# MLP, second product: one addition to the residual for both output tiles of an item

### What does this kernel compute?

```python
h = rms_norm(x, norm_mlp)
x = x + jnp.square(jax.nn.relu(h @ w_ff1)) @ w_ff2
```

### Which lines change?

One VectorE instruction, over two neighbouring banks and two neighbouring tiles of the residual, takes the place of the two additions of an item. It runs at the place where the second of the two ran. For this the banks are dealt anew, so that the two banks of every f2 item lie side by side with the lower one for j = 0: X in banks 0 and 2 (was 0 and 1), W in 1 (was 4), F2 in 3 and 4 (was 2 and 3); the last mean goes to bank 3. TensorE's waits on `f2_added` for either tile are now for the joint addition two items back, and one wait on `alo_ready` at the start of a group moves from the second tile to ahead of the first.

```diff
-        A_BANK, G_BANK, O_BANK, MEAN = 0, 4, 2, 2
-        X_BANK, W_BANK, Y_BANK, F2_BANK, A12_BANK, A22_BANK = 0, 4, 5, 2, 6, 7
+        A_BANK, G_BANK, O_BANK, MEAN, LAST_MEAN = 0, 4, 2, 2, 3
+        X_BANK, W_BANK, Y_BANK, F2_BANK, A12_BANK, A22_BANK = (0, 2), 1, 5, 3, 6, 7
...
         def f2_bank(sb, d, j):
 
-            aside = (W_BANK, X_BANK + (last_pair(sb) + 1) % 2)[j]
+            aside = sorted((W_BANK, X_BANK[(last_pair(sb) + 1) % 2]))[j]
             return F2_BANK + j if (d + sb) % 2 else aside
...
-                last_in_bank[bank] = last_in_cell[cell] = 2 * i + j + 1
+                last_in_bank[bank] = last_in_cell[cell] = 2 * i + 2
...
-            def evict(t, j):
+            def evict(t):
 
                 it, i = feed.items[t], feed.f2_before[t]
-                m, c = cell_of(it, j)
-                if it.n == 0 and it.d == 0 and j == 0:
+                m, c = cell_of(it, 0)
+                if it.n == 0 and it.d == 0:
                     dve.wait_ge(x1f_in, 32 * (it.half + 1))
-                dve.wait_ge(f2_done, 2 * i + j + 1)
-                if cell_before[i, j]:
-                    dve.wait_ge(f2_added, cell_before[i, j])
-                to = x1f[:, m, c * QN:(c + 1) * QN]
-                dve.tensor_tensor(to, ps[:, f2_bank(sb_of(it), it.d, j), 0:QN], to, ALU.add).then_inc(f2_added, 1)
+                dve.wait_ge(f2_done, 2 * i + 2)
+                if cell_before[i, 0]:
+                    dve.wait_ge(f2_added, cell_before[i, 0])
+                bank = f2_bank(sb_of(it), it.d, 0)
+                to = x1f[:, m:m + 2, c * QN:(c + 1) * QN]
+                dve.tensor_tensor(to, ps[:, bank:bank + 2, 0:QN], to, ALU.add).then_inc(f2_added, 2)
...
                 if 0 < t <= END and feed.items[t - 1].kind == "f2":
-                    evict(t - 1, 1)
+                    evict(t - 1)
...
                 if 5 <= t < 5 + KD:
                     add_squares(t - 5)
-                if t < END and feed.items[t].kind == "f2":
-                    evict(t, 0)
                 if t in feed.strip_at:
                     scale_strip(feed.strip_at.index(t))
...
                         if d == 0:
                             c_done.wait(pe, 3 * last_pair(sb) + 1)
+                            pe.wait_ge(alo_ready, 7 * last_pair(sb))
                     for j in range(2):
-                        if it.n % 2 == 0 and d == 0 and j == 1:
-                            pe.wait_ge(alo_ready, 7 * last_pair(sb))
                         if bank_before[i, j]:
                             pe.wait_ge(f2_added, bank_before[i, j])
```

More of the change, by code:

```diff
@@ L2274, in z_bank @@
         def z_bank(pg, d):
-            return {B11: Y_BANK, T1: A12_BANK, B22: A22_BANK}.get(d, X_BANK + pg % 2)
+            return {B11: Y_BANK, T1: A12_BANK, B22: A22_BANK}.get(d, X_BANK[pg % 2])
         def aside(pg):
@@ L2652, in squared @@
             def squared(pg, k):
-                z = ps[:, (A12_BANK, A22_BANK, Y_BANK, X_BANK + pg % 2)[k], 0:QN]
+                z = ps[:, (A12_BANK, A22_BANK, Y_BANK, X_BANK[pg % 2])[k], 0:QN]
                 if k < 3:
@@ L2677, in _ @@
                     f1_done.wait(act, 7 * pg + d)
-                    bank = (X_BANK + pg % 2, W_BANK, X_BANK + pg % 2)[d - 1]
+                    bank = (X_BANK[pg % 2], W_BANK, X_BANK[pg % 2])[d - 1]
                     act.activation(snap[d - 1], ps[:, bank, 0:QN], ACT.Copy).then_inc(snapped.sem, 1)
@@ L2701, in _ @@
                     act.wait_ge(mean_done, NBLK)
-                    act.activation(rs2, ps[:, MEAN], ACT.Ln, bias=eps[:, 0:1]).then_inc(ln_done, 1)
+                    act.activation(rs2, ps[:, LAST_MEAN], ACT.Ln, bias=eps[:, 0:1]).then_inc(ln_done, 1)
                     act.wait_ge(ln_done, NBLK)
@@ L2819, in combine @@
             def combine(pg, d):
-                y, z12, z22, x = (ps[:, k, 0:QN] for k in (Y_BANK, A12_BANK, A22_BANK, X_BANK + pg % 2))
+                y, z12, z22, x = (ps[:, k, 0:QN] for k in (Y_BANK, A12_BANK, A22_BANK, X_BANK[pg % 2]))
                 u = aside(pg)
@@ L2914, in _ @@
                 if 0 < t <= END and feed.items[t - 1].kind == "f2":
-                    evict(t - 1, 1)
+                    evict(t - 1)
                 for pg, d in feed.pairs_near(t, 4, 6):
-                    x, w, y, z12, z22 = (ps[:, k, 0:QN] for k in (X_BANK + pg % 2, W_BANK, Y_BANK, A12_BANK, A22_BANK))
+                    x, w, y, z12, z22 = (ps[:, k, 0:QN] for k in (X_BANK[pg % 2], W_BANK, Y_BANK, A12_BANK, A22_BANK))
                     f1_done.wait(dve, 7 * pg + d)
@@ L2967, in mean_square @@
                 pe.wait_ge(sq_step, (b + 1) * (KD + 1) + 2)
-                pe.matmul(ps[:, MEAN], ones[:], rs[:], start=True, stop=True).then_inc(mean_done, 1)
+                pe.matmul(ps[:, LAST_MEAN if b == LAST else MEAN], ones[:], rs[:], start=True, stop=True).then_inc(mean_done, 1)
             for b in range(NBLK):
@@ L3017, in _ @@
                         c_done.wait(pe, 3 * pg + 2)
-                    x = X_BANK + pg % 2
+                    x = X_BANK[pg % 2]
                     bank, fresh = ((x, True), (W_BANK, True), (x, False), (W_BANK, False), (x, False), (Y_BANK, True),
```

### What does the profiler show before the change?

The page is one execution under the profiler, slowest core; times in us unless marked ns, Lnnn a source line. Parts: engine busy times, 40 slices in busy tenths (PEclk is TensorE's granted clock), DMA queues, the critical chain, the costliest instruction groups (busy, mean ns, idle before and its releaser), DMA issues.

```text
span 2444.3 us, 38526 instructions
## 1 busy us (share of the span) xinstructions
PE 2413.0 (99%) x11936; PEld 2127.7 (87%) x11936; DVE 1946.7 (80%) x2706; ACT 1279.0 (52%) x2222; POOL 1380.9 (56%) x1112
## 2 busy tenths in 40 slices
PE   8999999999999999999999999999999999999999
PEld 6888888888777777778888888999999899999999
DVE  7987598888798888896767679888888977777777
ACT  7555112122577777773444446555555565555563
POOL 0004756464467666654444435666666876666665
PEclk9999999999999999999999999999999999999999
DMA  5445223222563222225666563333332452222222
GB/s 189 168 163 181 93 85 88 86 88 72 145 159 81 50 62 50 45 66 180 190 204 201 197 224 122 111 96 93 93 94 89 149 183 70 70 74 79 73 70 87
DMA packets 179783, 282.37 MB, mean 116 GB/s; under 512 B 48304, under 2 KB 83632, under 8 KB 179504
## 3 DMA queue, kind: packets, MB, share of 16 engines
q1 hardware_dynamic: 179344, 280.21, 36.8%
q10 hardware_dynamic: 288, 0.27, 0.0%
HBM read 205.58 MB, written 64.75 MB: 111 GB/s over the span
## 4 chain that ended last, share of the span: by engine, by line
PE 92%; DVE 4%; issue 1%; DMA 1%; ACT 1%; SPq 0%; POOL 0%; DVEq 0%; ACTq 0%
PE banks L63 9%; PE banks L65 9%; PE banks L64 9%; PE banks L3024 6%; PE banks L3027 6%; PE banks L3026 6%; PE banks L3048 6%; PE banks L3051 6%; PE banks L3050 5%; PE p_acc L63 3%; PE p_acc L64 3%; PE p_acc L65 3%; PE banks L1955 3%; PE banks L1954 3%; PE banks L1908 3%; PE banks L1906 3%
## 5 line engine op out<-in xcount | busy, mean ns | idle before, releaser
L2537 POOL TENSOR_TENSOR t_wlo<-f_s,t_whi 128x512 fp32r<-128x512 f32 x256 | 359.8, 1407 | 192.8 <-ACT t_whi L2568 192.6
L1743 POOL TENSOR_TENSOR a_plo<-a_p,a_phi 128x512 fp32r<-128x512 f32 x236 | 304.3, 1302 | 146.4 <-DVE a_phi L1874 138.6
L2810 DVE TENSOR_TENSOR f_x<-banks,f_x 128x384 f32<-128x384 f32 x448 | 237.5, 550 | 92.0 <-PE banks L3051 91.8
L2528 POOL TENSOR_TENSOR t_wlo<-t_wraw,t_whi 128x1024 fp32r<-128x1024 f32 x67 | 164.1, 2449 | 218.6 <-ACT t_whi L2553 218.6
L2568 ACT ACTIVATE t_whi<-f_s 128x512 fp32r<-128x512 f32 x256 | 161.5, 631 | 163.8 <-PE banks L3051 140.4
L3024 PE MATMUL banks<-block,t_whi 128*128 128x384 f32 x720 | 243.1, 338 | 3.1 <-DVE banks L2925 2.5
L1789 ACT ACTIVATE a_p<-banks 128x512 f32<-128x512 f32 x320 | 190.6, 596 | 98.0 <-PE banks L1955 88.4
L3027 PE MATMUL banks<-block,t_wlo 128*128 128x384 f32 x720 | 241.8, 336 | 0.0
L3026 PE MATMUL banks<-block,t_whi 128*128 128x384 f32 x704 | 236.2, 336 | 0.0
L3048 PE MATMUL banks<-block,t_whi 128*128 128x384 f32 x608 | 205.2, 337 | 4.7 <-DVE f_x L2810 4.0
L3051 PE MATMUL banks<-block,t_wlo 128*128 128x384 f32 x608 | 204.3, 336 | 0.0
(11 more groups left out here) (380 smaller groups left out, 7248.5 us busy)
## 6 DMA issues: line engine op xcount, KB each, us to landing
t_wraw<-w_tail_t SPq DMA_DIRECT2D x136, 512.0 KB, 3.8
a_quotient<-w_tail_t SPq DMA_DIRECT2D x64, 512.0 KB, 4.2
block<-roped_scratch SPq DMA_DIRECT2D x146, 128.0 KB, 2.7
w_raw<-w_in_t SPq DMA_DIRECT2D x31, 512.0 KB, 4.0
proj_scratch<-s_gate SPq DMA_DIRECT2D x48, 256.0 KB, 2.1
t_graw<-proj_scratch SPq DMA_DIRECT2D x24, 512.0 KB, 3.8
p_sw<-p_qn SPq DMA_DIRECT2D x60, 128.0 KB, 2.1
roped_scratch<-p_r_hi SPq DMA_DIRECT2D x30, 256.0 KB, 2.2
```

The lines of the kernel that those rows point to most:

```text
L1743: pool.tensor_tensor(p_lo[s][:], p32[s][:], f32(p_hi[s][:]), ALU.subtract).then_inc(plo_pool, 1)
L2537: pool.tensor_tensor(weights_of(t, ring_lo[t % 4]), source(t), f32(weights_of(t, ring_hi[t % 4])), ALU.subtract).then_inc(lo_pool.sem, 1)
L2810: dve.tensor_tensor(to, ps[:, f2_bank(sb_of(it), it.d, j), 0:QN], to, ALU.add).then_inc(f2_added, 1)
```

### How fast was the old version?

| | |
|---|---|
| time, median of 3 runs | 2446.07 us (2445.0 to 2453.58) |
| the profiled execution's own time | 2446.11 us |
| its span | 2444.3 us |
| TensorE matmuls busy | 2413.0 us (99%) |
| VectorE busy | 1946.7 us (80%) |
| ScalarE busy | 1279.0 us (52%) |
| GpSimd busy | 1380.9 us (56%) |
| mean granted TensorE clock | 0.998 of full speed |
| additions to the residual (L2810) | 448, 237.5 us busy, from 1531.5 to 2440.8 us |

### What was expected?

TensorE was taken to bound the MLP. About +2 us from six strip groups, perhaps 0.5 from preparing groups and 0.4 from the last addition summed to +2 to +3 us: 2448.5 us, between 2444 and 2454.

### Did it help?

The kernel needs nearly the same time, 0.34% more.

| | before | with the joint addition |
|---|---|---|
| time, median of 12 runs each | 2448.52 us (2444.81 to 2453.58) | 2455.18 us (2452.07 to 2462.88) |
| ratio | | 1.0034, 95% interval 1.0024 to 1.0043 |
| span of the profiled execution | 2444.3 us | 2452.3 us |
| VectorE busy | 1946.7 us | 1966.6 us |
| TensorE waiting on the residual addition, MLP | 8.5 us, 16 times | 17.5 us, 27 times |

The kernel became slower by about a third of a per cent. The last line of the table counts matmuls alone. The 13.4 us in 24 cases of the earlier trace rows are the 8.5 us in 16 cases ahead of matmuls and 4.9 us in 8 cases ahead of weight loads, which overlap with matmuls; the 11.2 us of issue there are all ahead of weight loads.

What follows compares the result with a forecast made beforehand.

Steps and rivals of the forecast that it cites:

- In the second half VectorE keeps up: no change.: Second half of the MLP: VectorE keeps up with TensorE there, so the joint addition changes nothing in the time.
- The strip term: First half's six strip groups: first tile's addition moves behind strip work, item 3 waits some 1.3 us; +0.3 us each, about +2.
- The preparing groups: Groups in which the second half's operands are prepared: the change may add 0.5 us.
- The last addition: The last residual addition of the kernel: the change may add 0.4 us.
- The duration: Joint addition on VectorE: estimated 0.95 us, where two in a row take 1.01 us, so VectorE saves little.
- the most to be won is 13.4 us: TensorE's waits on the residual addition ahead of the second product's first matmul, 24 cases: 13.4 us was the most winnable.

### Why the time rose, and what the prediction had of it

The kernel took 2455.18 us in place of 2448.52, +6.7 us, a ratio of 1.0034 (1.0024 to 1.0043). Forecast were 2448.5 us, between 2444 and 2454, from a time before of 2446.07, so +2.4 us. The time before was the median of three executions, and twelve give 2.4 us more; that part of the miss is not of the change. The change itself cost 4.2 us more than forecast.

The second product runs in groups of 14 items, 12 matmuls each. Every item has two output tiles, each in a PSUM bank, and item t+2 reuses the banks of item t; "lost" is the time from a group's first matmul to the next group's, less 168 times the 0.1725 us between matmuls that don't wait. Six groups of the first half have strip work for the second half's input between their additions, the last two of that half prepare the rest of its operands.

**Main cause.** The joint addition changed which of VectorE and GpSimd starts first. An item's addition now starts only when the second tile is done, and keeps VectorE 0.87 us from there, where the second of two additions kept it 0.47. With it the first weight sum behind it on VectorE starts 0.98 us behind the item's last matmul in the changed kernel, and started 0.51 us behind it in the kernel before. GpSimd's low part (its subtraction for the low parts of the weights) starts 0.75 us behind that matmul in either kernel. So the weight sum used to start first and now starts second. A weight sum (both inputs in SBUF) and GpSimd's low part hardly run side by side: with the sum first, it takes 0.68 us and GpSimd 1.61; with GpSimd first, GpSimd takes 1.31 and the sum 1.64, ending 0.56 us behind it. Of 240 weight sums, 107 started behind GpSimd in the kernel before and 152 in the changed one, and all of them together take 265.5 us in place of 232.1.

The Trainium skill has this rule (SBUF — State Buffer, section "Who interferes with whom"): a VectorE instruction with two SBUF inputs contends with a GpSimd instruction that reads SBUF, the pair of ports is an exclusive lock, and "Issue order, not op shape, decides who blocks". This trace agrees with it, with those numbers, and the additions and splits of 384 columns that read a PSUM bank stay at a mean of 0.55 us in both kernels.

Two such late sums and the finishing of hidden tiles then push the addition of the 10th item past the start of the 12th, which needs its banks: TensorE waits 0.55 us there and 0.24 at the 13th, in the groups of the second half but the last; in the first half the six groups with strip work have the same. TensorE's lost time in the first six groups of the second half rose from 0.59 to 1.11 us each.

That this is the cause there, and that the late release of the banks costs nothing there by itself, is shown from both sides. With the joint addition kept and GpSimd made to wait for the sum, those groups lose 0.18 us, the same as the kernel before with that wait (0.17), and the whole takes 2438.41 us (0.9968). With the additions of the kernel before and the sum made to come second, they lose 1.14 us; at the 12th and 13th item that is 0.62 us of wait, where the changed kernel has 0.79 and the kernel before 0.14. What makes up the 0.17 us between was not tried by itself. Two narrow additions that both wait for the second tile give 1.0024 (1.0013 to 1.0035) and lose 0.97; two that do not, at the same place, give 0.9989 (0.9977 to 1.0002) and 0.59. The new banks alone give 1.0007, an interval that holds 1.

**Where the forecast failed: "In the second half VectorE keeps up: no change."** The prediction gave that term nothing, without a reason, and so took the durations of the other VectorE instructions as fixed. They are not; which of the two engines comes first was decided by 0.23 us, in the kernel before as in the changed one. The half that was called unchanged holds 3.8 us of TensorE's new lost time (six times 0.52 and 0.7 in the seventh group), and the same waits at the 12th and 13th item, some 0.5 us a group, lie in the six strip groups of the first half. The trace before had a sign of it: in the kernel before the groups of weight sums, all of 128x512, have means between 725 and 1556 ns, which asks for a reason.

**The strip term**, the first tile's addition coming only behind the strip work, was right as a mechanism and too small in size. It was replayed as +0.3 us for each of six groups, with a wait of 1.3 us ahead of the 4th item in place of 1.0. Measured: 1.72 us there, where the kernel before loses 1.22 at the 4th and 5th, so +0.5 us and 3.0 us in all (2.3 if the first, slower matmul behind each wait is counted too). What the late release costs by itself: with the order put right in both, the joint addition loses 0.72 us at that item, the separate ones nothing.

**The preparing groups**, +0.5 us in the forecast, changed by nothing that one profile shows (6.14 and 6.09 us). With GpSimd's wait in both kernels the joint addition costs 2.5 us there (7.30 and 4.77).

**The last addition**, +0.4 us in the forecast, cost 1.5: the time from the last matmul's start to the end rose from 3.89 to 5.40 us. The addition ends 0.5 us later behind the last matmul, and both tiles are ready at once, so that four stores are issued one behind another where two were left. Stores on the queue of SyncE, changed kernel: start and length of the issue.

```profile
2448.25 0.33 SPq L2511 DMA_DIRECT2D y_t<-f_x  x1
2448.62 0.46 SPq L2512 DMA_DIRECT2D y_t<-f_x  x1
2449.12 0.45 SPq L2511 DMA_DIRECT2D y_t<-f_x  x1
2449.62 0.46 SPq L2512 DMA_DIRECT2D y_t<-f_x  x1
```

Two narrow additions that both wait for the second tile give 4.93 us, so 1.0 of the 1.5 us is that wait and the stores behind it.

**The duration** of the joint addition was forecast as 0.95 us and is 950 ns; the little that it saves was right too. The bound "the most to be won is 13.4 us" was wrong. It took idle time ahead of weight loads for matmul waits: of the 24 cases 16 with 8.5 us are ahead of matmuls. And idle time is less than what TensorE loses, since a matmul lasts 0.33 us and the next can start 0.17 us behind its start: counted from the starts, the groups of the second product lost 22.8 us in the kernel before (six times 2.07, 6.14, six times 0.59 and 0.7). The additions were late in part because weight sums before them were. One wait more on GpSimd in the kernel before took 18.6 us off (2429.52 us against 2448.11, ratio 0.9932, 0.9917 to 0.9947).

**The sum of the parts**, by the profiled executions, the strip term and the waits at the 12th and 13th item taken together: six strip groups +5.4, seven groups of the second half +3.8 and a last one +0.2, the first product's groups -1.0, the preparing groups 0, the end +1.5: +9.9 us. The spans differ by 8.0. The rest lies ahead of the second product: the MLP began 2.7 us sooner in this execution (it began between 1477.8 and 1485.5 us in the profiles of the study), and its first three pairs lost 0.9 us more. Both are put down to the execution and not to the change, which is not shown. Those pairs lose 6.2 us in three of the kernels and 7.1 in the other five, among them the kernel before with GpSimd's wait; why was not tried.

The two causes do not simply add. With the order left to chance, the joint addition costs 0.34%. By TensorE's lost time more than half of it is the exchange of order (4.0 us in the second half and about 3 in the strip groups, of 9.9), the rest lies at the strip work and at the end; this split is an estimate. With the order settled, it costs 0.36% (give or take about 0.2), in the strip groups (4.9 us), the preparing groups (2.5) and at the end (1.5), which are the places of the late release of the banks and of the stores.

### What carries over to other kernels?

Merging two instructions on an engine that waits for its input anyway moves the start of the whole to the later input, and that shift can cost more than the merge saves: here 0.06 us of VectorE saved for an item, 0.4 us of delay gained. When VectorE and GpSimd both work from SBUF, look in the timeline at which starts first and by how much, and treat a duration that varies between 0.67 and 1.84 us at one shape, as that of the weight sums does, as a wait in disguise. If the order matters, fix it with a semaphore: one wait on the engine with slack was worth 0.7% here (2448.11 to 2429.52 us).

### What was not expected of the hardware?

- Whichever of the two engines starts first takes what it takes alone (0.68 us for the sum, 1.31 for GpSimd's low part), and the second pays: 1.64 us for the sum, 1.61 for the low part. VectorE loses more by coming second (0.96 us) than GpSimd (0.30).
- Instructions of VectorE overlap at their ends: two additions of 550 ns take 1.01 to 1.02 us in a row, and the next instruction starts 0.93 us behind the first of them; behind the joint one of 950 ns it starts after 0.87. What merging saves of VectorE is thus 0.06 us an item, not the 0.15 that the durations suggest (twice 550 less 950).
